# Four ring slots of split expert rows, each at its own byte distance from the normed tokens

## The chip, the cores and the metric

One NeuronCore of a Trainium2 chip runs the whole kernel. The metric is device time in microseconds, from three executions: 2307.98, 2313.6 and 2319.12, median 2313.6 us. The kernel is one layer of an encoder applied to 512 tokens, all in 32-bit floats.

## The reference, cut to what matters

```python
# D_MODEL = 1024, 512 tokens, 128 x 128 = 16384 experts, 8 heads, 16 experts chosen per head
def peer_ffn(x, w_query, sub_keys, expert_u, expert_v):
    qry = (t @ w_query).reshape(nt, PEER_HEADS, 2, PEER_QDIM // 2)
    s = jnp.einsum('thzd,hzkd->thzk', qry, sub_keys)
    top_s, top_i = lax.top_k(s, PEER_TOPK)
    ...
    def block(args):
        act = jax.nn.gelu(jnp.einsum('td,thkd->thk', tb, expert_u[ib]), approximate=False)
        wts = act * gb
        return jnp.einsum('thk,thkd->td', wts, expert_v[ib])
# layer: h += mixers(RMSNorm(h)); h += peer_ffn(RMSNorm(h)); h += sigmoid(RMSNorm(h) W_g) * (p W_p); RMSNorm(h)
```

Before and after the expert layer the block computes two sequence mixers (a state space scan and a gated delta rule) and a gated projection. Only the expert layer's first half is touched.

## The kernel before, in words

The kernel computes the expert layer densely: for all 16384 experts the products of their first rows (`expert_u`) with all 512 tokens, a gelu, and then the weighted sum of second rows (`expert_v`). Products of 32-bit floats are made of three matmuls. Each operand is split into a high part, rounded to the type float32r, and the remainder, the low part; `products` (L174 to L183) issues for each of 8 k tiles high x high (L180), high x low (L181) and low x high (L182), all into one PSUM bank. The first operand of a matmul is the stationary tile, 128 x 128 here, loaded by an instruction of its own (PEld in the profile); the second is the moving one, 128 x 512, which streams through.

The **up stage** is `up_stage`. `expert_u` comes in 128 blocks of 128 experts, 512 KB each. A ring of four slots (`RING`) holds them: SyncE loads block j into slot j mod 4 of `u`, ScalarE's `split` writes the high part `uh` (L1931), VectorE's `low_part` writes the remainder `ul` (L1755), TensorE makes the block's 24 matmuls with `uh` and `ul` as stationary tiles and the normed tokens `m.nh`, `m.nl` (`n_high`, `n_low`) as moving ones, ScalarE writes the gelu (L1943), and SyncE stores it. Semaphores keep each of these in order; SyncE, ScalarE and TensorE's order is that of the blocks. Beside it VectorE searches the largest key scores and computes gates, its low parts placed between the steps by a planned pace (`PACE`, `LEAD`), and GpSimd scatters gates (L1912). At the end of the up stage the **down stage** starts, with its own products (L2391 to L2393) of `w` (stationary) and `v` (moving).

Addresses. `Region.take` lays tiles one behind the other, sizes rounded up to 32 bytes. Before `h`, the constants take 8704 bytes, which is 34 x 256; `h`, `n_high` and `n_low` follow, 16 KB each. The regions begin at 57.25, 73.25, 89.25, 169.25 KB and the like, all multiples of 256 bytes. So `n_high`, `n_low`, `u`, `uh`, `ul`, and the stationary and moving tiles of the down stage all begin at the same remainder modulo 256. An exception is in the first stage: `column_strip` has 135 columns (540 bytes, rounded to 544), and `row_selectors` lies behind it, 32 bytes off that remainder. The strip is itself read as a stationary tile from column 7 down to column 0 (L517), once for each of 8 heads, so from 28 down to 0 bytes off; the group that begins at 84.7 us is the first of two rounds, so the one at 105.05 us reads from column 4 on (16 bytes), that at 124.50 us from column 1 (4 bytes), and that at 130.82 us from column 0.

In the second stage some matmuls (L872) have as moving operand a slice that is broadcast: four columns of `decay_high` or `decay_low`, each repeated 128 times. In the first stage 24 matmuls have a stationary tile of only 64 columns (`w_small_high`, `w_small_low`).

Of the kernel before, what the change touches and what calls it, by code (L numbers as in the profile page):

```python
# [7 lines left out]
ACT = mybir.ActivationFunctionType  # L8
AX = mybir.AxisListType
F32 = mybir.dt.float32  # L10
F32R = mybir.dt.float32r
U32 = mybir.dt.uint32

P = 128
# [5 lines left out]
D = 1024  # L20
KT = D // P
# [12 lines left out]
DENSE = 3  # L34
TD = DENSE * P
PICK = T // P - DENSE


SQUARES = ["eye", "ones", "le", "ge", "lt", "gt"] + [f"lvl{b}" for b in (1, 2, 4, 8, 16, 32, 64)] + ["iota"]
# [61 lines left out]
class Region:  # L101
# [6 lines left out]
    def take(self, name, shape, dt=F32):  # L108
        size = 4 * int(np.prod(shape[1:]))
        size += -size % 32  # L110
        assert self.at + size <= self.end, (name, self.at + size - self.end)
        t = self.nc.alloc_sbuf_tensor_at(f"{name}_sb", shape, dt, offset=self.at)
        self.at += size
        return t


def bits32(x):

    return x.bitcast(F32)
# [8 lines left out]
AT_XT, AT_OG, AT_CH, AT_WORK, AT_END = 57.25, 73.25, 89.25, 169.25, 222.5  # L128
AT_SCORES = 57.25
KB_DOWN = 56  # L130
# [43 lines left out]
def products(pe, out, stationary, moving, ready=lambda k: None):  # L174


    n = len(stationary)
    for k, ((ah, al), (bh, bl)) in enumerate(zip(stationary, moving)):
        ready(k)
        pe.matmul(out, ah, bh, start=k == 0, stop=False)  # L180
        pe.matmul(out, ah, bl, start=False, stop=False)  # L181
        last = pe.matmul(out, al, bh, start=False, stop=k == n - 1)  # L182
    return last  # L183
# [1351 lines left out]
def expert_stages(nc, m):  # L1535

    g_dense = m.g_dense
    a_dense = nc.dram_tensor("a_dense", (PEER_K, P, T), F32, kind="Internal").ap()
    m.scores = m.region(AT_SCORES, AT_SCORES + 32).take("key_scores", [P, TT, NHZ, PEER_K])
    sel = m.region(AT_SCORES, AT_SCORES + KB_SELECTED)  # L1540
    m.v_row, m.a_at = sel.take("chosen_expert", [P, PICK, HK], U32), sel.take("chosen_gelu_at", [P, PICK, HK], U32)
    m.v_gate = sel.take("chosen_gate", [P, PICK, HK])
    down = DownLoads(nc, m, g_dense, a_dense)
    down_stage(nc, m, down, g_dense, a_dense)
    end_stage(nc, m)
# [157 lines left out]
def up_stage(nc, m, g_dense, a_dense, down, opening, merge):  # L1703
# [4 lines left out]
    RING = 4  # L1708
# [14 lines left out]
    PLACED = {head: n + 1 for n, head in enumerate(HEADS)}  # L1723
    r = m.region(AT_SCORES + 32, AT_END - KB_DOWN)
    take = lambda name, shape, dt=F32: r.take(f"up_{name}", shape, dt)
    u, uh, ul = take("u", [P, RING, KT, P]), take("u_high", [P, RING, KT, P], F32R), take("u_low", [P, RING, KT, P], F32R)
    av = take("gelu", [P, RING, T])
    spare = take("spare", [P, NHZ * PEER_K])
    top_v, top_i, top_f = take("top_v", [P, NHZ, TOPK]), take("top_i", [P, NHZ, TOPK], U32), take("top_f", [P, NHZ, TOPK])
# [10 lines left out]
    high, low, prod, gelu = sem("u_high_done"), sem("u_low_done"), sem("products"), sem("gelu_done")  # L1740
# [6 lines left out]
    def vector(dve):  # L1747
# [4 lines left out]
        def low_part():  # L1752
            j, n = split[0], split[0] % RING
            dve.wait_ge(high, j + 1)
            dve.tensor_tensor(ul[:, n, :, :], u[:, n, :, :], bits32(uh[:, n, :, :]), ALU.subtract).then_inc(low, 1)  # L1755
            split[0] += 1

        def spent(us):

            split[1] += us  # L1760
            if split[1] >= PACE and split[0] < PEER_K:
                split[1] -= PACE
                low_part()
# [19 lines left out]
        for n in range(2):  # L1783
            low_part()
        for c, (tt, h0, h1) in enumerate(ORDER):
# [46 lines left out]
            if tt < DENSE:  # L1832
                dve.tensor_copy(place[:, tt, ks], at_f[:, ks])
                for h in range(h0, h1):

                    before = slice(0, (h + 1) * TOPK)
                    for q in range(TOPK):
                        k = h * TOPK + q
# [11 lines left out]
        for n in range(split[0], PEER_K):  # L1850
            low_part()
            if VALUES_AT + RING <= n < VALUES_AT + RING + DOWN_J - 1:
                opening.value_low(dve, n - VALUES_AT - RING)
            if n == PEER_K - RING:
                dve.wait_ge(low, n + 1)
                opening.value_low(dve, DOWN_J - 1)
            if n == WEIGHED_AT:
                opening.weigh(dve)
# [66 lines left out]
    def scalar(act):  # L1925
        act.sem_inc(gelu, RING)

        def split(j):
            n = j % RING
            act.wait_ge(u_in[n], 16 * (j // RING + 1))  # L1930
            act.activation(uh[:, n, :, :], u[:, n, :, :], ACT.Copy).then_inc(high, 1)  # L1931

        query.act(act, split)
        for j in range(PEER_K):
            for c in range(len(ORDER)):
                if j == max(exp_at[c] - RING, 0):
                    gate = gates_of(*ORDER[c])
                    act.wait_ge(maxed, c + 1)
                    act.activation(gate, gate, ACT.Exp).then_inc(exped, 1)
            n = j % RING  # L1940
            act.wait_ge(prod, j + 1)
            act.wait_ge(a_stored[n], 16 * (j // RING + 1))
            act.activation(av[:, n, :], m.ps[:, n, :], ACT.Gelu).then_inc(gelu, 1)  # L1943
            if j + RING < PEER_K:
                split(j + RING)
            if VALUES_AT <= j < VALUES_AT + DOWN_J:
                assert max(exp_at) - RING < VALUES_AT
                if j == VALUES_AT:
                    opening.values_loaded(act)
                opening.value_high(act, j - VALUES_AT)  # L1950
            if j in (WEIGHTS_AT, WEIGHTS_AT + 1):
                for n in range(DOWN_J // 2):
                    opening.weight_high(act, (j - WEIGHTS_AT) * (DOWN_J // 2) + n)

    def tensor(pe):
        query.pe(pe)
        query.bank_free(pe, 8 + RING - 1)
        with pe.Fori(0, BLOCKS) as i:
            for n in range(RING):
                pe.wait_ge(low, i * RING + (n + 1))  # L1960
                pe.wait_ge(gelu, i * RING + (n + 1))
                products(pe, m.ps[:, n, :], [(uh[:, n, k, :], ul[:, n, k, :]) for k in range(KT)],
                         [(m.nh[:, k, :], m.nl[:, k, :]) for k in range(KT)]).then_inc(prod, 1)

    return UpStage(vector, sync, gpsimd, scalar, tensor, gelu, prod, a_stored, stored, 16 * (BLOCKS + 1), selected, UNITS)


# [60 lines left out]
def down_stage(nc, m, down, g_dense, a_dense):  # L2028
# [6 lines left out]
    r = m.region(AT_SCORES + KB_SELECTED, AT_END - KB_DOWN)  # L2035
    take = lambda name, shape, dt=F32: r.take(f"down_{name}", shape, dt)
# [3 lines left out]
        vh[b], vl[b] = (take(f"v{b}_{x}", [P, JB, D], F32R) for x in ("high", "low"))  # L2040
    wh[1], wl[1] = (take(f"w1_{x}", [P, JB, TD], F32R) for x in ("high", "low"))
    picked, w4 = take("picked_gelu", [P, PICK, HK]), take("picked_weights", [P, 2, PICK, JB])
    r = m.region(AT_SCORES + 80, AT_END - KB_DOWN)
    wp = take("w_ple_proj", [P, 2, KP, CW])
    wh[0], wl[0] = (take(f"w0_{x}", [P, JB, TD], F32R) for x in ("high", "low"))
    pT, odd = take("p_t", [P, KP, T]), take("odd_rows_sum", [P, PICK, D])
    sums = lambda u: (m.h[:, DENSE + u, :], odd[:, u, :])
# [32 lines left out]
    opening = FirstBlock(down, vh, vl, wh, wl, v_high, v_low, weighed, w_high, w_low)  # L2080
    merge = merge_programs(m)
    up = up_stage(nc, m, g_dense, a_dense, down, opening, merge)
    with nc.Block() as block:

# [33 lines left out]
        def _(pool):  # L2118
            def picks(n):
                for u in range(PICK):  # L2120
                    for k in range(n * JB, (n + 1) * JB):
                        at = bass.IndirectOffsetOnAxis(ap=m.a_at[:, u, k:k + 1], axis=0)
                        pool.indirect_dma_start(picked[:, u, k:k + 1], None, gelus, at).then_inc(gelu_in[n % 2], 16)  # L2123

            def rows(n):
                for u in range(PICK):
                    for q in range(JB):
                        c = (n * PICK + u) * JB + q
                        s = c % ROW_SLOTS
                        if c >= ROW_SLOTS:  # L2130
                            pool.wait_ge(taken, c - ROW_SLOTS + 3)
                        at = bass.IndirectOffsetOnAxis(ap=m.v_row[:, u, n * JB + q:n * JB + q + 1], axis=0)
                        pool.indirect_dma_start(m.rows[:, s, :], None, experts, at).then_inc(row_in[s], 16)  # L2133
# [393 lines left out]
```

## Time and profile before

| | |
|---|---|
| median of three executions | 2313.6 us |
| profiled execution, time | 2303.6 us |
| profiled execution, span | 2301.7 us |
| TensorE matmuls busy | 2246.4 us, 98% |
| VectorE / ScalarE / GpSimd busy | 1489.4 / 909.0 / 1098.3 us |
| up stage | about 1010 to 1707 us |
| down stage | about 1707 to 2231 us |

The span is that of the instructions of the core, the time that of the whole execution. Matmuls overlap in the profile, each being listed for 389 ns while the next starts earlier, so the distance of two starts tells the rate and the duration does not. PEclk is the share of the full TensorE clock (2.4 GHz) that was granted.

### The profile page before, as it was taken

What the parts mean: (1) busy time and instruction counts of PE and PEld (TensorE: products, weight loads), DVE (VectorE), ACT (ScalarE), POOL (GpSimd) and SP (SyncE); (2) the same over time, 40 slices, a digit from 0 to 9 for tenths busy, and PEclk for the clock granted to TensorE, in tenths of its full rate; (3) what the DMA queues carried; (4) which work ended last, traced back from release to release, by engine and by line L of the source; (5) the groups of instructions that cost most, each with busy time, mean ns of one, the idle gap of its engine ahead of it and who ended that gap; (6) DMA issues with size and microseconds to landing.
All of it is one profiled execution on the core that took longest, in us unless ns stands there. A gap on an engine that the chain in (4) does not pass through costs nothing.

```text
span 2301.7 us, 31020 instructions
## 1 busy us (share of the span) xinstructions
PE 2246.4 (98%) x10876; PEld 1873.3 (81%) x10876; DVE 1489.4 (65%) x3500; ACT 909.0 (39%) x1449; POOL 1098.3 (48%) x885
## 2 busy tenths in 40 slices
PE   8999899899989999999999999999999999999998
PEld 6787788788888888888888888888888888888885
DVE  4544566567654353068888888883239887878783
ACT  6454465344443333243333333333323333333343
POOL 3433232445424333426666666666527766555600
PEclk9999999999999999999999999999999999999999
DMA  4222011254424332234444444446478999999940
GB/s 170 81 84 75 27 56 47 95 181 160 133 75 149 110 110 110 73 98 141 151 140 149 143 146 147 142 151 228 161 251 330 388 373 364 345 362 346 362 171 37
DMA packets 160321, 394.71 MB, mean 171 GB/s; under 512 B 27376, under 2 KB 93168, under 8 KB 149872
## 3 DMA queue, kind: packets, MB, share of 16 engines
q1 hardware_dynamic: 125424, 326.32, 40.8%
q0 software_dynamic: 34816, 67.41, 8.0%
q8 instruction: 38, 0.62, 0.1%
q14 instruction: 43, 0.35, 0.1%
HBM read 328.45 MB, written 65.21 MB: 171 GB/s over the span
## 4 chain that ended last, share of the span: by engine, by line
PE 68%; DVE 1%; ACT 1%; DMA 1%; issue 0%; POOL 0%; DVEq 0%; POOLq 0%
PE ps L1331 13%; PE ps L182 11%; PE ps L180 11%; PE ps L181 11%; PE ps L2391 7%; PE ps L2393 7%; PE ps L2392 7%; PE ps L1664 1%; PE ps L2443 1%; DMA down_picked_gelu_sb<-a_dense,chosen_gelu_at_sb 0%; DMA a_dense<-up_gelu_sb 0%; POOL down_picked_gelu_sb L2123 0%; PE ps L1414 0%; PE ps L2421 0%; ACT ffn_norm_scaled_sb L1555 0%
## 5 line engine op out<-in xcount | busy, mean ns | idle before, releaser
L1912 POOL DMA_INDIRECT g_dense<-up_gates_summed_sb,up_gate_at_sb x384 | 415.5, 1082 | 265.5 <-issue 222.0
L180 PE MATMUL ps<-n_high_sb,up_u_high_sb 128*128 128x512 f32 x1024 | 398.4, 389 | 0.0
L182 PE MATMUL ps<-n_high_sb,up_u_low_sb 128*128 128x512 f32 x1024 | 398.4, 389 | 0.0
L181 PE MATMUL ps<-n_low_sb,up_u_high_sb 128*128 128x512 f32 x1024 | 398.3, 389 | 0.0
L2391 PE MATMUL ps<-down_v_high_sb,down_w_high_sb 128*128 128x512 f32 x768 | 298.9, 389 | 0.6 <-DVE down_w_low_sb L2167 0.6
L2393 PE MATMUL ps<-down_v_high_sb,down_w_low_sb 128*128 128x512 f32 x768 | 298.8, 389 | 0.0
L2392 PE MATMUL ps<-down_v_low_sb,down_w_high_sb 128*128 128x512 f32 x768 | 298.8, 389 | 0.0
L1755 DVE TENSOR_TENSOR up_u_low_sb<-up_u_sb,up_u_high_sb 128x1024 fp32r<-128x1024 f32 x128 | 156.3, 1222 | 143.6 <-ACT up_u_high_sb L1931 143.2
L2311 ACT ACTIVATE down_v_high_sb<-down_v_sb 128x1024 fp32r<-128x1024 f32 x120 | 125.8, 1048 | 309.5 <-PE ps L2393 292.5
L1943 ACT ACTIVATE up_gelu_sb<-ps 128x512 f32<-128x512 f32 x128 | 76.5, 598 | 406.3 <-PE ps L182 406.2
L2133 POOL DMA_INDIRECT expert_rows_sb<-expert_v,chosen_expert_sb x128 | 157.0, 1227 | 158.5 <-DVE h_sb L2183 59.2
L182 PEld LDWEIGHTS ps<-n_high_sb,up_u_low_sb 128*128 128x128 f32 x1024 | 192.2, 188 | 40.0
L181 PEld LDWEIGHTS ps<-n_low_sb,up_u_high_sb 128*128 128x128 f32 x1024 | 192.2, 188 | 39.9
L180 PEld LDWEIGHTS ps<-n_high_sb,up_u_high_sb 128*128 128x128 f32 x1024 | 192.2, 188 | 39.8
L2165 DVE TENSOR_TENSOR down_v_low_sb<-down_v_sb,down_v_high_sb 128x1024 fp32r<-128x1024 f32 x124 | 151.3, 1220 | 84.4 <-ACT down_v_high_sb L2311 70.5
L2123 POOL DMA_INDIRECT down_picked_gelu_sb<-a_dense,chosen_gelu_at_sb x128 | 148.3, 1159 | 72.2 <-issue 71.4
L2391 PEld LDWEIGHTS ps<-down_v_high_sb,down_w_high_sb 128*128 128x128 f32 x768 | 144.1, 188 | 30.8 <-DVE down_v_low_sb L2165 1.0
L2393 PEld LDWEIGHTS ps<-down_v_high_sb,down_w_low_sb 128*128 128x128 f32 x768 | 144.1, 188 | 30.0
L2392 PEld LDWEIGHTS ps<-down_v_low_sb,down_w_high_sb 128*128 128x128 f32 x768 | 144.1, 188 | 29.9
L683 DVE SCALAR_TENSOR_TENSOR channels_sb<-ps,column_params_sb,channels_sb 128x510 f32<-128x510 f32 (+1 forms) x120 | 89.3, 747 | 117.5 <-ACT channels_sb L587 114.6
L460 POOL TENSOR_TENSOR w_low_sb<-w_slots_sb,w_high_sb 128x2048 fp32r<-128x2048 f32 x19 | 87.5, 4605 | 142.8 <-ACT w_high_sb L545 142.8
L1294 POOL TENSOR_TENSOR merge_low_sb<-merge_slots_sb,merge_high_sb 128x2048 fp32r<-128x2048 f32 x18 | 83.8, 4657 | 147.7 <-ACT merge_high_sb L1289 147.7
(360 smaller groups left out, 4616.0 us busy)
## 6 DMA issues: line engine op xcount, KB each, us to landing
up_u_sb<-expert_u SPq DMA_DIRECT2D x128, 512.0 KB, 3.9
down_v_sb<-expert_v SPq DMA_DIRECT2D x32, 2048.0 KB, 12.0
a_dense<-up_gelu_sb SPq DMA_DIRECT2D x128, 256.0 KB, 2.2
g_dense<-nought_sb SPq DMA_DIRECT2D x8, 3072.0 KB, 11.2
down_gelu_sb<-a_dense SPq DMA_DIRECT2D x32, 768.0 KB, 4.8
down_gates_sb<-g_dense SPq DMA_DIRECT2D x32, 768.0 KB, 6.3
w_slots_sb<-w_conv SPq DMA_DIRECT2D x19, 1024.0 KB, 4.8
query_slots_sb<-peer_query SPq DMA_DIRECT2D x8, 1024.0 KB, 6.0
```

Of the source, the lines that this page charges most:

```text
L180: pe.matmul(out, ah, bh, start=k == 0, stop=False)
L181: pe.matmul(out, ah, bl, start=False, stop=False)
L182: last = pe.matmul(out, al, bh, start=False, stop=k == n - 1)
L1331: last = pe.matmul(m.ps[:, banks + f, :], a[u], b[v], start=kt == 0 and n == 0, stop=kt == KT - 1 and n == 2)
L1755: dve.tensor_tensor(ul[:, n, :, :], u[:, n, :, :], bits32(uh[:, n, :, :]), ALU.subtract).then_inc(low, 1)
L1912: pool.indirect_dma_start(cells, at, summed[:, tt, k:k + 1], None).then_inc(stored[tt], 16)
L2123: pool.indirect_dma_start(picked[:, u, k:k + 1], None, gelus, at).then_inc(gelu_in[n % 2], 16)
L2133: pool.indirect_dma_start(m.rows[:, s, :], None, experts, at).then_inc(row_in[s], 16)
L2165: dve.tensor_tensor(vl[b][:, j, :], v[:, b, j, :], bits32(vh[b][:, j, :]), ALU.subtract).then_inc(v_low, 1)
L2391: pe.matmul(m.ps[:, q, :], wh[b][:, j, t], vh[b][:, j, c], start=start, stop=False)
L2392: pe.matmul(m.ps[:, q, :], wh[b][:, j, t], vl[b][:, j, c], start=False, stop=False)
L2393: return pe.matmul(m.ps[:, q, :], wl[b][:, j, t], vh[b][:, j, c], start=False, stop=stop)
```

## The change

The two tiles for high and low parts, each four slots of 4096 bytes per partition, become one tile `parts`, in which slot n's high part begins at float `U_AT[n]` and its low part 1024 floats behind. `U_AT` is 4, 2113, 4176 and 6240 floats, that is 16, 8452, 16704 and 24960 bytes: 16, 4, 64 and 128 bytes modulo 256. `parts` begins where `uh` began. It is 384 bytes longer than the two tiles were, so the tiles behind it move by 384 bytes, and the region of the down stage that begins behind it by 512 bytes.

```diff
+U_AT = (4, 2113, 4176, 6240)
...
-    u, uh, ul = take("u", [P, RING, KT, P]), take("u_high", [P, RING, KT, P], F32R), take("u_low", [P, RING, KT, P], F32R)
+    u, parts = take("u", [P, RING, KT, P]), take("u_parts", [P, U_AT[-1] + 2 * D], F32R)
+    uh, ul = ([parts[:, at + x:at + x + D].rearrange("p (k i) -> p k i", i=P) for at in U_AT] for x in (0, D))
...
-            dve.tensor_tensor(ul[:, n, :, :], u[:, n, :, :], bits32(uh[:, n, :, :]), ALU.subtract).then_inc(low, 1)
+            dve.tensor_tensor(ul[n], u[:, n, :, :], bits32(uh[n]), ALU.subtract).then_inc(low, 1)
...
-            act.activation(uh[:, n, :, :], u[:, n, :, :], ACT.Copy).then_inc(high, 1)
+            act.activation(uh[n], u[:, n, :, :], ACT.Copy).then_inc(high, 1)
...
-                products(pe, m.ps[:, n, :], [(uh[:, n, k, :], ul[:, n, k, :]) for k in range(KT)],
+                products(pe, m.ps[:, n, :], [(uh[n][:, k, :], ul[n][:, k, :]) for k in range(KT)],
...
-    r = m.region(AT_SCORES + 80, AT_END - KB_DOWN)
+    r = m.region(AT_SCORES + 80.5, AT_END - KB_DOWN)
```

## Rows read from the trace of the kernel before

**Rows 1.** The page, engines: busy us, share of the span, instructions.
```profile
PE 2246.4 (98%) x10876; PEld 1873.3 (81%) x10876; DVE 1489.4 (65%) x3500; ACT 909.0 (39%) x1449; POOL 1098.3 (48%) x885
```

**Rows 2.** Busy time by stretch: up stage, down stage.
```profile
core 0: us, PE busy (x) PEld busy (x) DVE busy (x) ACT busy (x) POOL busy (x), PEclk, DMA share, GB/s
...
1010.00:1707.00 697.00, 697.00 (x3079) 577.18 (x3079) 512.92 (x1980) 248.67 (x313) 416.47 (x385) 1.00 0.48 156
1707.00:2231.00 524.00, 523.37 (x2315) 433.13 (x2314) 430.69 (x548) 183.39 (x265) 305.32 (x256) 1.00 0.92 346
```

**Rows 3.** Waits from 1010 to 1706 us, longest first.
```profile
engine line waited for: us in total, times, longest us
ACT up_gelu_sb L1943 <- PE ps L182: 401.3, 115, 4.8
POOL g_dense L1912 <- issue: 222.0, 381, 5.7
DVE up_u_low_sb L1755 <- ACT up_u_high_sb L1931: 143.2, 81, 8.6
```

**Rows 4.** Timeline of TensorE, opening of the up stage.
```profile
start us, us, engine line op out<-in xcount [idle before <-releaser]
...
1010.60 0.39 PE L181 MATMUL ps<-n_low_sb,up_u_high_sb 128*128 128x512 f32 x1
...
1011.06 0.40 PE L180 MATMUL ps<-n_high_sb,up_u_high_sb 128*128 128x512 f32 x1
1011.30 0.39 PE L181 MATMUL ps<-n_low_sb,up_u_high_sb 128*128 128x512 f32 x1
1011.52 0.39 PE L182 MATMUL ps<-n_high_sb,up_u_low_sb 128*128 128x512 f32 x1
...
1012.68 0.39 PE L181 MATMUL ps<-n_low_sb,up_u_high_sb 128*128 128x512 f32 x1
```

**Rows 5.** Timeline of TensorE, last matmul of the up stage.
```profile
1706.51 0.39 PE L182 MATMUL ps<-n_high_sb,up_u_low_sb 128*128 128x512 f32 x1
```

**Rows 6.** Groups, weight loads of the up stage: busy us, mean ns.
```profile
L180 PEld LDWEIGHTS ps<-n_high_sb,up_u_high_sb 128*128 128x128 f32 x1024 | 192.2, 188 | 39.8
```

**Rows 7.** Timeline of TensorE, second stage, around two broadcast moving operands.
```profile
295.77 0.39 PE L872 MATMUL ps<-decay_steps_high_sb,ssd_masks_sb 128*128 128x512 f32 x1
296.00 0.39 PE L872 MATMUL ps<-decay_steps_low_sb,ssd_masks_sb 128*128 128x512 f32 x1
296.23 0.38 PE L872 MATMUL ps<-decay_high_sb,ssd_masks_sb 128*128 128x512 f32 x1
296.44 0.38 PE L872 MATMUL ps<-decay_low_sb,ssd_masks_sb 128*128 128x512 f32 x1
296.66 0.39 PE L872 MATMUL ps<-decay_steps_high_sb,ssd_masks_sb 128*128 128x512 f32 x1
```

**Rows 8.** Timeline of TensorE, first of 24 narrow stationary tiles, and the matmul behind them.
```profile
27.70 0.40 PE L180 MATMUL ps<-n_high_sb,w_small_high_sb 128*64 128x512 f32 x1
...
33.22 0.39 PE L180 MATMUL ps<-n_high_sb,w_high_sb 128*128 128x512 f32 x1
```

**Rows 9.** Timeline of TensorE, four matmuls with the row selectors.
```profile
265.86 0.40 PE L182 MATMUL ps<-n_high_sb,w_low_sb 128*128 128x512 f32 x1
266.09 0.39 PE L492 MATMUL ps<-norms_high_sb,row_selectors_sb 128*128 128x512 f32 x1
266.32 0.39 PE L492 MATMUL ps<-norms_low_sb,row_selectors_sb 128*128 128x512 f32 x1
266.55 0.40 PE L492 MATMUL ps<-norms_high_sb,row_selectors_sb 128*128 128x512 f32 x1
266.79 0.40 PE L492 MATMUL ps<-norms_low_sb,row_selectors_sb 128*128 128x512 f32 x1
```

**Rows 10.** Timeline of TensorE, strip read 16, 4 and 0 bytes off.
```profile
104.82 0.39 PE L182 MATMUL ps<-n_high_sb,w_low_sb 128*128 128x512 f32 x1
105.05 1.02 PE L517 MATMUL ps<-squares_of_sb,column_strip_sb 128*128 128x512 f32 x2
...
124.26 0.40 PE L182 MATMUL ps<-n_high_sb,w_low_sb 128*128 128x512 f32 x1
124.50 1.02 PE L517 MATMUL ps<-squares_of_sb,column_strip_sb 128*128 128x512 f32 x2
...
130.59 0.39 PE L182 MATMUL ps<-n_high_sb,w_low_sb 128*128 128x512 f32 x1
130.82 1.02 PE L517 MATMUL ps<-squares_of_sb,column_strip_sb 128*128 128x512 f32 x2
```

**Rows 11.** One line's instructions, the two splits: min/median/max ns.
```profile
L1931 ACT ACTIVATE up_u_high_sb<-up_u_sb x128: 1047/1052/1062, 995.8 to 1686.8; 128x1024 fp32r<-128x1024 f32 x128
...
L1755 DVE TENSOR_TENSOR up_u_low_sb<-up_u_sb,up_u_high_sb x128: 1203/1226/1275, 1001.0 to 1688.6; 128x1024 fp32r<-128x1024 f32 x128
```

**Rows 12.** The page, DMA issues: KB each, median us to landing.
```profile
a_dense<-up_gelu_sb SPq DMA_DIRECT2D x128, 256.0 KB, 2.2
```

**Rows 13.** The chain that ended last, end of the up stage.
```profile
1706.67 0.24 PE ps L182
1706.93 0.61 ACT up_gelu_sb L1943
1707.56 5.07 DMA a_dense<-up_gelu_sb
```

## The prediction

> **What bounds the kernel now.** I read the page's engine table first: TensorE's matmuls cover 98% of the span, no other engine more than 65% [rows 1]. The table by stretch then says where: in the stretch from 1010 to 1707 us, where the changed tiles are read, TensorE is busy for all of 697 us at the full granted clock (1.00, its 2.4 GHz level), while VectorE works 513 us, GpSimd 416 us and the DMA queues 48% of the time [rows 2]. The waits of that stretch show nobody for whom TensorE waits: ScalarE waits 401 us for TensorE's products, and VectorE's `up_u_low` waits only for ScalarE's split [rows 3]. So a product of the up stage starts when the last one lets it, and the time of this stage is 3072 matmuls by the distance between two starts. The column of durations (389 ns) is of no use for that, as neighbours overlap; the distance is read from start times.
>
> At the opening of the stage the starts are 0.22 to 0.24 us apart: the nine steps from 1010.60 to 1012.68 take 2.08 us, 231.1 ns each [rows 4]. From 1012.68 to the last one at 1706.51, 3061 steps, they take 693.83 us, which is 226.67 ns each [rows 4, 5]. The reader is to see two things: a matmul of the same shape has more than one price, and after some nine of them the stream settles on one that never changes again, through 128 changes of slot. At 2.4 GHz 512 columns need 213.3 ns, so the settled matmul carries 13.3 ns of something else.
>
> **What that something is.** While a matmul streams its moving rows, the next one's stationary tile is loaded (the PEld rows of each line, 188 ns each) [rows 6]. Four places of the trace show that the surplus hangs on how these two reads of SBUF meet. First, where the moving operand is one column repeated 128 times (the third and fourth matmul of [rows 7], `decay_high` and `decay_low`), two steps take 0.43 us, 215 ns each: with almost nothing read on the moving side, the surplus is nearly gone though a tile is loaded all the same. Second, in the 24 products with a stationary tile of 64 columns, from 27.70 to 33.22 us, a step takes 5.52 / 24 = 230.0 ns, and the stream never settles [rows 8]. Third, `row_selectors` lies behind a strip of 135 columns (544 bytes), so it begins 32 bytes off the remainder modulo 256 that all other operands share; the four steps during which it is loaded, from 265.86 to 266.79, take 232.5 ns each, out of a stream that had been settled, and none of the four is a settled one [rows 9]. Fourth, the strip itself is read from 28 down to 0 bytes off: the step that loads it is 0.24 us at 4 bytes off, and 0.23 at 16 and at 0 bytes off [rows 10]; printed to 10 ns that is weak, but it is the only row with two of the four new distances. Every settled stretch of this kernel has both operands at one remainder modulo 256 (the addresses follow from the list of tiles).
>
> The Trainium skill (TensorE: Matmul & The Clock Gate, "Step-by-step: what each phase is for") says otherwise: the engine has two independent SBUF read ports, and loading the next weights does not take bandwidth from the running matmul. By it the sum below would be nothing; the 215 against 226.67 ns speak against it, and it becomes a rival. The same page ("Wait — 56ns, not 53.3ns?") gives 215.7 ns from start to start for 512 columns; the trace has that only in the rows with the repeated column.
>
> **The change part by part.**
> (1) *The products.* No instruction is added or removed: 128 blocks of 24 matmuls remain. What changes is the distance of the stationary tiles (`uh`, `ul`) from `n_high` and `n_low`: 0 modulo 256 for all before, now 16, 4, 64 and 128 bytes for slots 0 to 3. Inside a slot `ul` lies 4096 bytes behind `uh` and tile k 512 bytes behind tile k-1, so the distance modulo 256 stays through its 24 matmuls. Not one of the four distances is measured for a stream in this trace. The bounds: below, 215 ns [rows 7], (215 - 226.67) x 3072 = -35.8 us; above, 0.24 us, the longest printed step of [rows 4], +13.3 x 3072 = +41 us. Between them I take the price of a stream that has not settled, since the nearest rows (32 bytes off, and the short load) are of that kind: 231.1 ns, with 230.0 and 232.5 as its own ends. That is 4.44 ns x 3072 = **+13.6 us**, ends +10.2 and +17.9 us.
> (2) *The splits.* `activation` writes `uh` (1052 ns) and `tensor_tensor` reads it and writes `ul` (1226 ns), at new addresses [rows 11]. One of each per block of 24 x 226.67 = 5440 ns: even twice as long they would be hidden behind products four slots deep. Nothing. Without that cover it would be 128 times the growth, but no row shows any growth.
> (3) *The tiles behind.* The gelu, the gates and the search tiles move up 384 bytes, `w_ple_proj`, the first weight pair, `p_t` and the sums 512 bytes. The down stage's stationary tiles `w0` move by a multiple of 256 against `v0`, so its 2304 products keep 226.67 ns; the gelu's store (2.2 us on the queue) is hidden behind the next products [rows 12]. `w_ple_proj` and `p_t`, which meet in the last projections, move by the same 512 bytes. Nothing.
> (4) *What follows the up stage.* The last gelu, its store (5.07 us) and the gathers behind it start later by the same amount and run beside the first down blocks as before [rows 13]. A slower up stage gives GpSimd's scatters and VectorE more time; a faster one would still leave VectorE 184 us of slack. No queue gets work, no wait is added.
> Sum: +13.6 us. The profiled execution has a span of 2301.7 and a time of 2303.6 us, 10 us under the median of the runs, 2313.6; the surplus per matmul does not hang on that, so I add it to the median: 2313.6 + 13.6 = **2327.2 us** (on the profiled execution 2317.2).
>
> **Rivals.**
> (B) *Distances of 64 and 128 settle, 16 and 4 do not.* [rows 9] say nothing of multiples of 64, and [rows 10] set 4 bytes apart from 16. Then 1536 x 4.44 = 6.8 us, and 32 times a stream that must settle again on entering slot 2, 9 x 4.44 = 40 ns, 1.3 us: +8.1 us, 2321.7.
> (C) *The change does nothing for the time*: the ports are apart, or each slot settles on 226.67 anyway. 0 to 128 x 40 ns = 5.1 us, 2313.6 to 2318.7. For it: 128 settled slot changes in [rows 5]. Against it: [rows 7] and [rows 9]. This is the case of the skill's rule of two ports.
> (D) *Faster.* The load of the stationary tile falls between the moving reads at some distance, and the surplus falls to that of [rows 7]. It needs the place where the reads meet to be set by the address alone. With all four slots -35.8 us (2277.8); with two, -17.9 us (2295.7); it decides the sign from two slots on, if the other two lose less. Against it: both measured departures from distance 0 or from the full load cost time.
> (E) *Dearer than unsettled.* Slots 0 and 1, whose distances are below a multiple of 64 bytes, take the longest step, 240 ns, on every matmul and the others 231.1: 1536 x 13.3 + 1536 x 4.44 = +27.3 us, 2340.9. The Trainium skill (SBUF — State Buffer, "Specifications (TRN2)") says that SBUF lines are 16 bytes and each crossing costs; by it the slot 4 bytes off, whose 512-byte rows touch one line more, is the dearest. [rows 10] point the same way.
>
> **How the numbers follow.** Forecast 0.42, B 0.18, C 0.17, D 0.11, E 0.12. 0.5% is 11.6 us, about what a measurement of this kernel can tell from no change. Slower: nearly all of the forecast (its low end, 10.2, is just inside), E, and a little of B: 0.38 + 0.12 + 0.02 = 0.52. Same: the rest of the forecast, B, C, a little of D: 0.38. Faster: 0.10. The range leaves out most of D and the far end of E: from 2306 (case C, with runs scattering from 2308 to 2319) to 2342. The forecast's own range is 2323.8 to 2331.5.
>
> **What would show it.** In the profile after, the starts of the up stage must be read slot by slot: 24 steps each, slot n every fourth block. My step is right if the four means lie between 230.0 and 232.5 and the up stage takes about 711 us instead of 697. B is right if slots 2 and 3 end at 226.67, C if all do, D if any lies under 226. The down stage must still step at 226.67 and take 524 us; if it does not, part 3 is wrong. TensorE must still wait for nobody in the up stage. What would make the forecast wrong is a distance at which the stream settles on another price, above or below, for which no row exists.

## The result and the profile after

The changed kernel takes 2323.75 us (median of 7, 2321.69 to 2324.29), the kernel before beside it 2307.98 us (median of 7). The ratio is 1.0069, 95% interval 1.0054 to 1.0084: slower by 0.7%, some 16 us. The forecast was 13.6 us slower.

The page's table of engines and the table by stretch, of the kernel after, answer to [rows 1] and [rows 2]:

```profile
PE 2266.7 (98%) x10876; PEld 1876.0 (81%) x10876; DVE 1488.6 (64%) x3500; ACT 909.0 (39%) x1449; POOL 1102.0 (47%) x885
```

```profile
1010.00:1725.00 715.00, 715.00 (x3087) 578.32 (x3086) 515.77 (x1989) 251.47 (x315) 423.95 (x385) 1.00 0.46 151
1725.00:2250.00 525.00, 525.00 (x2321) 434.74 (x2321) 429.43 (x546) 183.41 (x265) 301.70 (x256) 1.00 0.92 347
```

The counts are the same, TensorE is busy for the whole up stage at a granted clock of 1.00, and every other engine has its old busy time within 4 us. Where the time went is read from TensorE's timeline. Two rows are the first matmul of the up stage and the first of the down stage; the five between are the first matmuls of five blocks in a row, in slots 0, 1, 2, 3 and 0:

```profile
1012.66 0.48 PE L181 MATMUL ps<-n_high_sb,up_u_parts_sb 128*128 128x512 f32 x1
...
1236.21 0.40 PE L181 MATMUL ps<-n_high_sb,up_u_parts_sb 128*128 128x512 f32 x1
1241.81 0.40 PE L181 MATMUL ps<-n_high_sb,up_u_parts_sb 128*128 128x512 f32 x1
1247.39 0.39 PE L181 MATMUL ps<-n_high_sb,up_u_parts_sb 128*128 128x512 f32 x1
1252.98 0.39 PE L181 MATMUL ps<-n_high_sb,up_u_parts_sb 128*128 128x512 f32 x1
1258.56 0.40 PE L181 MATMUL ps<-n_high_sb,up_u_parts_sb 128*128 128x512 f32 x1
...
1727.84 0.39 PE L2393 MATMUL ps<-down_v_high_sb,down_w_high_sb 128*128 128x512 f32 x1
```

The 3072 matmuls of the stage take 1727.84 - 1012.66 = 715.2 us, 232.8 ns each, where they took 696.4 us (1010.28 to 1706.73, the first matmul behind [rows 5]), 226.7 ns each: +18.7 us. A block of 24 takes 5.58 to 5.60 us instead of 5.44. As means over the 31 rounds after the first, slot 0 (16 bytes) steps at 233.2 ns, slot 1 (4 bytes) at 232.4, slot 2 (64 bytes) at 233.1, slot 3 (128 bytes) at 232.4. No slot comes back to 226.67 ns, and the four differ by less than 1 ns.

That is not to say that they are unsettled. In slot 2 the block that begins at 1247.39 us runs evenly; here is every sixth matmul of it, so that six steps lie between two rows:

```profile
1248.79 0.39 PE L181 MATMUL ps<-n_high_sb,up_u_parts_sb 128*128 128x512 f32 x1
...
1250.19 0.39 PE L181 MATMUL ps<-n_high_sb,up_u_parts_sb 128*128 128x512 f32 x1
...
1251.59 0.39 PE L181 MATMUL ps<-n_high_sb,up_u_parts_sb 128*128 128x512 f32 x1
```

Six steps take 1.40 us each time, 233.3 ns a step, where six settled ones at distance 0 take 1.36 us. In the other three slots the steps are uneven but repeat in a fixed order: slot 0 every six steps (1400 ns together), slots 1 and 3 every seven (1626.7 ns). Each slot has a steady state of its own, and a block is that state and the change from one slot to the next.

The profiled execution has a span of 2322.0 us against 2301.7, 20.3 more. 18.7 of it is the up stage. It began 2.4 us later (1012.66 against 1010.28), which is not the change's: that start lies anywhere from 1010.6 to 1013.8 us in the other profiles in which only tiles of the up and down stages differ. The down stage gave back 0.9 us.

The two splits and the waits of the stage, after, answer to [rows 11] and [rows 3]:

```profile
L1933 ACT ACTIVATE up_u_parts_sb<-up_u_sb x128: 1048/1052/1065, 998.1 to 1707.3; 128x1024 fp32r<-128x1024 f32 x128
...
L1757 DVE TENSOR_TENSOR up_u_parts_sb<-up_u_sb,up_u_parts_sb x128: 1204/1226/1282, 1003.3 to 1709.0; 128x1024 fp32r<-128x1024 f32 x128
```

```profile
ACT up_gelu_sb L1945 <- PE ps L183: 264.7, 76, 5.0
POOL g_dense L1914 <- issue: 223.1, 381, 5.7
DVE up_u_parts_sb L1757 <- ACT up_u_parts_sb L1933: 131.1, 65, 7.8
```

The medians of the two splits are unchanged to the nanosecond, with one slot 4 bytes off among them, and nobody appears for whom TensorE waits.

### The profile page after: what moved, and what is told of

Its sections match the earlier page's. It is cut to its first block, busy times and chain, and to the rows that moved or that the text cites. A ratio compares the mean times of both kernels' runs of the same rounds, so it can differ in the third digit from the quotient of the medians.

```text
span 2322.0 us, 31020 instructions
## 1 busy us (share of the span) xinstructions
PE 2266.7 (98%) x10876; PEld 1876.0 (81%) x10876; DVE 1488.6 (64%) x3500; ACT 909.0 (39%) x1449; POOL 1102.0 (47%) x885
## 4 chain that ended last, share of the span: by engine, by line
PE 69%; DVE 1%; ACT 1%; issue 0%; DVEq 0%
PE ps L1332 13%; PE ps L181 11%; PE ps L183 11%; PE ps L182 11%; PE ps L2393 8%; PE ps L2395 7%; PE ps L2394 7%; PE ps L1665 1%; PE ps L2445 1%; PE ps L1415 0%; PE ps L2423 0%; ACT ffn_norm_scaled_sb L1556 0%; DVE h_sb L1375 0%; PE ps L1598 0%; ACT merge_high_sb L1290 0%
## 5 line engine op out<-in xcount | busy, mean ns | idle before, releaser
L1914 POOL DMA_INDIRECT g_dense<-up_gates_summed_sb,up_gate_at_sb x384 | 423.0, 1102 | 266.4 <-issue 223.1
L181 PE MATMUL ps<-n_high_sb,up_u_parts_sb 128*128 128x512 f32 x1024 | 404.7, 395 | 0.0
L182 PE MATMUL ps<-n_low_sb,up_u_parts_sb 128*128 128x512 f32 x1024 | 403.9, 394 | 0.0
L183 PE MATMUL ps<-n_high_sb,up_u_parts_sb 128*128 128x512 f32 x1024 | 403.7, 394 | 0.0
L1757 DVE TENSOR_TENSOR up_u_parts_sb<-up_u_sb,up_u_parts_sb 128x1024 fp32r<-128x1024 f32 x128 | 156.4, 1223 | 159.3 <-ACT up_u_parts_sb L1933 131.1
L183 PEld LDWEIGHTS ps<-n_high_sb,up_u_parts_sb 128*128 128x128 f32 x1024 | 193.4, 189 | 46.5
L182 PEld LDWEIGHTS ps<-n_low_sb,up_u_parts_sb 128*128 128x128 f32 x1024 | 192.1, 188 | 45.9
L181 PEld LDWEIGHTS ps<-n_high_sb,up_u_parts_sb 128*128 128x128 f32 x1024 | 192.4, 188 | 44.8
```

The lines of the kernel that those rows point to most:

```text
L1757: dve.tensor_tensor(ul[n], u[:, n, :, :], bits32(uh[n]), ALU.subtract).then_inc(low, 1)
L1914: pool.indirect_dma_start(cells, at, summed[:, tt, k:k + 1], None).then_inc(stored[tt], 16)
```

## The experiments

Each kernel below is the changed one with another `U_AT`, and what else its diff shows. Distances are bytes modulo 256 between the stationary tiles of a slot and the normed tokens. Where five rows are shown, they are the first matmuls of five blocks in a row, slots 0 to 3 and 0 again, as above; a block's time divided by 24 is the price of a step. at_zero and all_128 were run several times; each of the others was run once and is read by the starts in its trace, not by its total.

**at_zero: the new layout, all distances 0.**

```diff
-U_AT = (4, 2113, 4176, 6240)
+U_AT = (0, 2048, 4096, 6144)
```

> Theory 1 (the byte distance between stationary tile and moving tokens, modulo 256, sets the price): the one tile for all parts is kept, with its moved tiles behind it, but all four slots lie at distance 0. The up stage steps at 226.67 ns in every slot again and takes 696.4 us; ratio to the kernel before 0.998 to 1.002. Theory 2 (the new layout of tiles, not the distance, costs the time): it stays near 715 us and ratio 1.007.

```profile
1229.53 0.39 PE L181 MATMUL ps<-n_high_sb,up_u_parts_sb 128*128 128x512 f32 x1
1234.97 0.39 PE L181 MATMUL ps<-n_high_sb,up_u_parts_sb 128*128 128x512 f32 x1
1240.41 0.39 PE L181 MATMUL ps<-n_high_sb,up_u_parts_sb 128*128 128x512 f32 x1
1245.85 0.39 PE L181 MATMUL ps<-n_high_sb,up_u_parts_sb 128*128 128x512 f32 x1
1251.29 0.39 PE L181 MATMUL ps<-n_high_sb,up_u_parts_sb 128*128 128x512 f32 x1
```

5.44 us a block, 226.67 ns a step, in every slot; up stage 696.7 us; ratio to the kernel before 1.0003 (0.9986 to 1.0019). The one tile, and the tiles moved behind it, cost nothing that shows: the whole loss of the up stage is the distance.

**all_128: all distances 128.**

```diff
-U_AT = (4, 2113, 4176, 6240)
+U_AT = (32, 2080, 4128, 6176)
```

> All four slots at distance 128. Theory 1: no slot settles on 226.67; all four step at 232.4 ns as slot 3 does in the changed kernel (7 steps of 1626.7 ns in turn), up stage 714 us, ratio 1.0075. Theory 3 (it is the change of distance from slot to slot that keeps the stream from settling): it settles on 226.67 within nine steps and stays there for all 128 blocks, 696.5 us, ratio 1.000.

```profile
1236.60 0.39 PE L181 MATMUL ps<-n_high_sb,up_u_parts_sb 128*128 128x512 f32 x1
...
1258.90 0.40 PE L181 MATMUL ps<-n_high_sb,up_u_parts_sb 128*128 128x512 f32 x1
```

The two rows are four blocks apart, first matmuls in slot 0. Four blocks take 22.30 us, 232.3 ns a step; the mean of every slot over 31 rounds is 232.4; up stage 714.0 us, ratio 1.0060 (1.0037 to 1.0084). With one distance through all 3072 matmuls the stream never comes back to 226.67 ns; its steps repeat every seven, 1626.7 ns together. So it is not the change from slot to slot that makes it dearer.

**both_128: tiles and tokens moved together.**

```diff
-U_AT = (4, 2113, 4176, 6240)
+U_AT = (32, 2080, 4128, 6176)
...
-    r.take("beside_256", [P, 32])
+    r.take("beside_256", [P, 64])
```

> All four slots 128 bytes on, as in all_128, but 128 bytes more stand ahead of h, so n_high and n_low lie 128 bytes on too: distance 0 in the up stage, 128 in the first stage and the query products. If the distance of the two operands counts: up stage 696.5 us at 226.67 ns, first stage and query slower. If the stationary tile's own address counts: up stage 714 us as in all_128, the first stage unchanged.

```profile
1238.88 0.39 PE L181 MATMUL ps<-n_high_sb,up_u_parts_sb 128*128 128x512 f32 x1
1244.32 0.39 PE L181 MATMUL ps<-n_high_sb,up_u_parts_sb 128*128 128x512 f32 x1
1249.76 0.39 PE L181 MATMUL ps<-n_high_sb,up_u_parts_sb 128*128 128x512 f32 x1
```

The up stage is back at 226.67 ns and 697.3 us, with the same tiles at the same addresses as in all_128. What counts is how the two operands lie to each other, not where either lies. That the remainder is to be taken modulo 256, and not 512, shows in the kernel before: the addresses put the up stage's tiles 256 bytes off `n_high` modulo 512 and the down stage's two operands 0 bytes off each other, and both stages step at 226.67 ns. The other side of the experiment shows in the groups of the first stage and of the query products, whose stationary tiles were not moved: their mean duration rises from 389 to 391 ns (403 in one group) to 395 or 396 (407), and the up stage begins at 1020.3 us, 6 to 10 us later than in the others. The groups of the query, in this kernel:

```profile
L1332 PE MATMUL ps<-n_high_sb,query_high_sb 128*128 128x512 f32 x128 | 50.6, 396 | 0.9 <-DVE n_low_sb L1591 0.9
```

Their starts are 237.7 and 229.0 ns apart in turn, 233.3 on average, though the distance is 128 bytes as in all_128, where a step takes 232.4. So the distance is most of the price, but not all of it.

**A scan of distances.** Four kernels, scan_mid, scan_high, scan_48 and scan_176 (in this order below), give each slot another distance.

```diff
-U_AT = (4, 2113, 4176, 6240)
+U_AT = (8, 2072, 4136, 6192)
...
+U_AT = (2, 2104, 4156, 6206)
...
+U_AT = (12, 2068, 4124, 6180)
...
+U_AT = (5, 2092, 4148, 6207)
```

> Slots at distances 32, 96, 160 and 192. Theory 1 with no distance but 0 being kind: all four between 232.0 and 233.5 ns, up stage about 715 us. A rival, a distance that settles on another whole multiple of 6.67 ns (220.0 or 213.3): one slot well under 226. The row selectors of the first stage (32 bytes off, 232.5 ns over four steps) say 232 to 233 for slot 0.

> Slots at distances 8, 224, 240 and 248, that is up to 32 bytes short of 256. Theory 1 as above: 232.0 to 233.5 ns in all. Rival (only the size of the offset from the nearest multiple of 256 matters, and small ones are kind): slots 0 and 3, 8 bytes off on either side, near 226.67 and the middle ones dearer.

> Slots at distances 48, 80, 112 and 144. Of the 13 distances measured, all but 0 cost 228.3 to 233.9 ns, and 192 and 240 were the cheapest of them. The four new ones are expected between 228.3 and 233.9; the rival that this is a search for a better place wants one at 220.0 or 224.4 ns.

> Slots at distances 20, 176, 208 and 252. Expected between 228.3 and 233.9 ns; 252, 4 bytes short of 256, near the 232.4 of 4 if a tile off the 16-byte grid pays for the grid, near 226.67 if only nearness to 0 counts. 20 and 252 off the 16-byte grid are expected no cheaper than 16 and 240.

The timeline of scan_high, whose slots lie at 8, 224, 240 and 248 bytes:

```profile
1235.85 0.39 PE L181 MATMUL ps<-n_high_sb,up_u_parts_sb 128*128 128x512 f32 x1
1241.39 0.40 PE L181 MATMUL ps<-n_high_sb,up_u_parts_sb 128*128 128x512 f32 x1
1246.99 0.40 PE L181 MATMUL ps<-n_high_sb,up_u_parts_sb 128*128 128x512 f32 x1
1252.49 0.40 PE L181 MATMUL ps<-n_high_sb,up_u_parts_sb 128*128 128x512 f32 x1
1258.09 0.39 PE L181 MATMUL ps<-n_high_sb,up_u_parts_sb 128*128 128x512 f32 x1
```

The blocks take 5.54, 5.60, 5.50 and 5.60 us. Read in this way, with each slot's commonest block divided by 24 (for 128 bytes that of all_128):

| distance, bytes | ns a step | distance | ns a step | distance | ns a step |
|---|---|---|---|---|---|
| 0 | 226.7 | 64 | 233.1 | 176 | 230.2 |
| 4 | 232.3 | 80 | 231.8 | 192 | 229.6 |
| 8 | 230.8 | 96 | 233.9 | 208 | 231.7 |
| 16 | 233.2 | 112 | 233.3 | 224 | 233.5 |
| 20 | 233.2 | 128 | 232.1 | 240 | 229.3 |
| 32 | 233.3 | 144 | 233.2 | 248 | 233.4 |
| 48 | 233.2 | 160 | 233.5 | 252 | 233.6 |

Of 21 distances none is under 226.7, and the nearest to it is 2.6 ns above (1.7 ns, 228.3 against 226.7, if the change of slot is left out and only the steady part of the block is taken). Two expectations named too narrow a range: 192 (229.6), 8 (230.8) and 240 (229.3) are cheaper than 232.0 ns, and 96 (233.9) is dearer than 233.5. 252 is neither near 4 nor near 0; size and sign of the offset order nothing. For the 16 distances of the scan this is one profile each, but there the block of a slot repeats to 1 ns in nearly all rounds. A block holds the change of slot too: 128 bytes read 232.1 to 232.9 ns in the kernels that have them, while the steady steps between are 232.4 in each. The whole kernels took 2321.6, 2321.7, 2323.4 and 2319.8 us once each, all above the kernel before on their chips (2306.4 and 2306.8).

**low_128: only the remainders displaced.** The high parts of the slots lie together at distance 0, the low parts behind them at 128.

```diff
-U_AT = (4, 2113, 4176, 6240)
+U_AT = (0, 1024, 2048, 3072)
+LOW_AT = 4096 + 32
...
-    uh, ul = ([parts[:, at + x:at + x + D].rearrange("p (k i) -> p k i", i=P) for at in U_AT] for x in (0, D))
+    uh, ul = ([parts[:, at + x:at + x + D].rearrange("p (k i) -> p k i", i=P) for at in U_AT] for x in (0, LOW_AT))
```

> Only the low parts lie 128 bytes off, the high ones at distance 0, so one load in three is displaced. If each displaced load costs its own surplus of 5.7 ns: 226.67 + 5.7 / 3 = 228.6 ns. If one displaced load in three is enough to keep the stream from settling: 230 to 232.4 ns, up stage 707 to 714 us.

```profile
1235.81 0.39 PE L182 MATMUL ps<-n_high_sb,up_u_parts_sb 128*128 128x512 f32 x1
1236.03 0.40 PE L183 MATMUL ps<-n_low_sb,up_u_parts_sb 128*128 128x512 f32 x1
1236.27 0.40 PE L184 MATMUL ps<-n_high_sb,up_u_parts_sb 128*128 128x512 f32 x1
1236.50 0.39 PE L182 MATMUL ps<-n_high_sb,up_u_parts_sb 128*128 128x512 f32 x1
```

With the added line the three matmuls stand at L182 (high x high), L183 (high x low) and L184 (low x high), and while one runs the stationary tile of the next is loaded. Three steps in turn, of 226.7, 232.5 and 234.2 ns in the means of their positions: 231.1 ns on average, up stage 710.1 us. The step of L182, under which a tile at distance 0 is loaded, is a settled one. That of L183, under which the displaced tile is loaded, is 5.8 ns longer. But the longest is the third, under which an undisplaced tile is loaded again. So after a displaced load both the step beside it and the one behind it are longer, and one such load in three does most of the harm of three in three (4.4 of 5.7 ns a step).

**one_128: three slots at 0, one at 128.**

```diff
-U_AT = (4, 2113, 4176, 6240)
+U_AT = (0, 2048, 4096, 6176)
```

> Slots 0 to 2 at distance 0, slot 3 at 128. By case B of the prediction slot 3 steps at 232.4 ns and slot 0 needs some nine steps (40 ns) to settle again, slots 1 and 2 stay at 226.67: 32 x (137 + 40) = 5.7 us, up stage 702 us. If the stream does not settle again within a slot, slots 0 to 2 are over 226.67 as well and the stage takes over 705 us.

The first four matmuls of a block in slot 0, behind a block in slot 3:

```profile
1234.48 0.39 PE L181 MATMUL ps<-n_high_sb,up_u_parts_sb 128*128 128x512 f32 x1
1234.71 0.40 PE L182 MATMUL ps<-n_low_sb,up_u_parts_sb 128*128 128x512 f32 x1
1234.94 0.39 PE L183 MATMUL ps<-n_high_sb,up_u_parts_sb 128*128 128x512 f32 x1
1235.17 0.39 PE L181 MATMUL ps<-n_high_sb,up_u_parts_sb 128*128 128x512 f32 x1
```

The stream is back at 226.67 ns after three steps, which cost 12 ns together (blocks of 5452 ns in slot 0, 5440 in slot 1), not the 40 ns that the prediction took for case B. Slot 3 steps at 232.9 ns, its change of slot included. The stage takes 703.7 us; 1.9 us of it are two single blocks in slot 2 with waits that no other round has.

**repeat: next to no reading on the moving side.** The products of the up stage use four columns of tokens, each 128 times, and so are not those of the layer. Distances 0, 4, 64 and 128.

```diff
-U_AT = (4, 2113, 4176, 6240)
+U_AT = (0, 2049, 4112, 6176)
...
-                         [(m.nh[:, k, :], m.nl[:, k, :]) for k in range(KT)]).then_inc(prod, 1)
+                         [tuple(x[:, k, 0:4].unsqueeze(2).broadcast_to([P, 4, P]) for x in (m.nh, m.nl)) for k in range(KT)]).then_inc(prod, 1)
```

> Slots at distances 0, 4, 64 and 128; the moving operand of the up products is four columns, each repeated 128 times, instead of 512 columns, so the products are not those of the layer, the load of the stationary tile is as before. If the surplus is the meeting of two reads of SBUF: 215 to 216 ns in all four slots, up stage near 662 us, no difference between distances. If loading a tile off the remainder costs time by itself: slots 1 to 3 still 5 to 6 ns over slot 0.

```profile
1219.96 0.38 PE L181 MATMUL ps<-n_high_sb,up_u_parts_sb 128*128 128x512 f32 x1
1225.14 0.38 PE L181 MATMUL ps<-n_high_sb,up_u_parts_sb 128*128 128x512 f32 x1
1230.33 0.38 PE L181 MATMUL ps<-n_high_sb,up_u_parts_sb 128*128 128x512 f32 x1
1235.51 0.38 PE L181 MATMUL ps<-n_high_sb,up_u_parts_sb 128*128 128x512 f32 x1
1240.68 0.38 PE L181 MATMUL ps<-n_high_sb,up_u_parts_sb 128*128 128x512 f32 x1
```

5.18 us a block, 215.8 ns a step, in all four slots. A tile off the remainder costs nothing by itself, at 4 bytes either. But the stage took 686.1 us, not 662. Its waits, and the granted clock behind the longest of them, from the table by stretch:

```profile
DVE down_gelu_sb L1997 <- DMA down_gates_sb<-g_dense: 34.5, 1, 34.5
PE ps L181 <- DVE up_u_parts_sb L1757: 19.8, 1, 19.8
```

```profile
1685.00:1692.00 7.00, 6.61 (x17) 5.35 (x18) 5.22 (x10) 2.11 (x5) 0.00 (x0) 0.55 0.82 286
```

VectorE waits for the gates, which come when GpSimd has scattered them (last scatter 1675.2 us), and has the last low parts behind that wait; TensorE then stood for 19.8 us and ran at its 1.2 GHz level afterwards, 427 ns a step. So at 3072 x 10.8 = 33 us less of TensorE's work the stage gave back 10 us: the wait on the scatters took most of the rest. My 662 us left it out.

**quarter_four_times and repeat_load: which reads.** Distances as in repeat; again the products are not those of the layer. In the first the moving operand is its first 128 columns four times over; in the second the stationary tile is one column 128 times, the moving operand whole.

```diff
-                         [(m.nh[:, k, :], m.nl[:, k, :]) for k in range(KT)]).then_inc(prod, 1)
+                         [tuple(x[:, k, 0:P].unsqueeze(1).broadcast_to([P, 4, P]) for x in (m.nh, m.nl)) for k in range(KT)]).then_inc(prod, 1)
```

```diff
-                products(pe, m.ps[:, n, :], [(uh[n][:, k, :], ul[n][:, k, :]) for k in range(KT)],
+                products(pe, m.ps[:, n, :], [tuple(x[:, k, 0:1].broadcast_to([P, P]) for x in (uh[n], ul[n])) for k in range(KT)],
```

> Slots at distances 0, 4, 64 and 128; the moving operand of the up products is the first 128 columns in sequence, four times over, so the products are not those of the layer. Each column is a new element again, unlike in the run repeat, but only 512 bytes are touched. If it is the reading in sequence that meets the load: the prices of the full operand, 226.67 ns at distance 0 and 232 to 233.5 at the others. If it takes the full 2048 bytes: less than that, down to 215.8 ns.

> Slots at distances 0, 4, 64 and 128 with the full 512 moving columns, but the stationary tile of the up products is one column repeated 128 times, so the products are not those of the layer. If the surplus is the meeting of the two reads, and either side may be thinned: near 215.8 ns in all four slots, as with the repeated moving columns. If the moving read alone carries the surplus (512 columns in sequence cost more than a repeated one, whatever is loaded): 226 ns and more.

The first matmuls of blocks in a row, first of quarter_four_times, then of repeat_load (slots 0 to 3):

```profile
1233.61 0.39 PE L181 MATMUL ps<-n_high_sb,up_u_parts_sb 128*128 128x512 f32 x1
1239.07 0.39 PE L181 MATMUL ps<-n_high_sb,up_u_parts_sb 128*128 128x512 f32 x1
1244.64 0.40 PE L181 MATMUL ps<-n_high_sb,up_u_parts_sb 128*128 128x512 f32 x1
1250.24 0.39 PE L181 MATMUL ps<-n_high_sb,up_u_parts_sb 128*128 128x512 f32 x1
1255.81 0.39 PE L181 MATMUL ps<-n_high_sb,up_u_parts_sb 128*128 128x512 f32 x1
```

```profile
1234.61 0.40 PE L181 MATMUL ps<-n_high_sb,up_u_parts_sb 128*128 128x512 f32 x1
1240.17 0.40 PE L181 MATMUL ps<-n_high_sb,up_u_parts_sb 128*128 128x512 f32 x1
1245.73 0.40 PE L181 MATMUL ps<-n_high_sb,up_u_parts_sb 128*128 128x512 f32 x1
1251.29 0.40 PE L181 MATMUL ps<-n_high_sb,up_u_parts_sb 128*128 128x512 f32 x1
```

With 128 columns in sequence, four times, the blocks take 5.46, 5.57, 5.60 and 5.57 us (227.2, 232.3, 233.3 and 232.2 ns a step in the means): the prices of the whole operand. A new element with every column is what matters, not the 2048 bytes. With one repeated stationary column the step is 231.7 ns in all four slots: the distance no longer counts, but the surplus stays, and distance 0 has lost its advantage. So thinning the moving side takes the surplus away, thinning the stationary side does not. One thing more stands in this trace: the stage's second block, from 1017.84 to 1023.33 us, steps at 228.9 ns and the first hardly differs, while the same slots at the same addresses step at 231.7 from the third block on. The addresses alone do not fix the price; what ran before counts too.

## Why the prediction was right, and where its size was off

*What bounds the kernel.* Right. The up stage grew by 18.7 us with TensorE busy throughout and waited for by others only. One remark on my reading: I called the column of durations of no use. Starts are the surer reading, but the mean duration followed too, from 389 to 394 or 395 ns, and in both_128 it was the quickest way to see which groups had been hit.

*Part 1, the price of a step.* The direction held: no slot steps at 226.67 ns any longer, and the distance is why (at_zero). The reason given for the price did not. I took the four slots for streams that have not settled; they do settle, within a few steps, each on a dearer price of its own, a single step of 233.3 ns in slot 2 and a round of six or seven steps in the others. That is what the last sentence of the prediction named as its weak point. [Rows 8], which I called never settled, are such a round as well: 236, 229, 224, 227, 234 and 230 ns, four times over. So it is in part luck that the mean of nine steps on the way to settling came out near four steady prices that it has nothing to do with. By my own sign, four means between 230.0 and 232.5 ns and a stage of about 711 us, two slots pass and two (233.2 and 233.1) do not, and the stage took 715.2. The size was off as follows. I took 231.1 ns, the mean of the nine steps of [rows 4]; measured were 232.8, so the term is 6.1 ns x 3072 = 18.7 us in the profiles and not 4.44 x 3072 = 13.6. That is outside even the ends that I gave the term (10.2 to 17.9 us), by 0.8 us. The better row was there: [rows 9], 232.5 ns, the only stretch of several displaced loads in a row, and I used it as the upper end alone. A distance of 32 bytes measured 233.3 in its own stream. [Rows 10], which I called weak, give one step for each distance and misled: they put 4 bytes above 16, and the streams put 16 (233.2) above 4 (232.3).

*Parts 2 to 4.* Right: at_zero, which has all of them and no distance, is at 1.0003; the splits kept their durations, the down stage its step (525 us in its stretch against 524), and no wait was added.

*The sum.* 2327.2 us was forecast by adding to the median of three runs, 2313.6. Seven runs put the kernel before at 2307.98, so the forecast time is 3.5 us too high while its difference is 2 us too small against the measured ratio (1.0069 x 2307.98 = 2323.9, +15.9).

*The rivals.* B is out: 64 and 128 do not settle on 226.67, and its 40 ns for coming back are 12. C in both forms is out: the step grows in all four slots. That also bears on the rule of the Trainium skill (TensorE: Matmul & The Clock Gate, "Step-by-step: what each phase is for") that loading the next weights takes nothing from the running matmul: for these float32r matmuls the measurement says otherwise, as the same tiles at the same addresses cost 226.7 or 232.4 ns by where the moving operand lies (both_128 against all_128). D is out for these four and for 16 other distances. E is out: the slot 4 bytes off, whose rows touch one line of 16 bytes more, is not dearer than that at 128 (232.4 both). The penalty of a crossed line, which the Trainium skill states (SBUF — State Buffer, "Specifications (TRN2)"), shows in no difference here.

*What stays open.* Shown are two things: the price hangs on how the operands lie to each other (all_128 and both_128), and it needs a moving operand that brings a new element with every column (repeat and quarter_four_times). That the two reads meet in SBUF is the reading that fits both; how they would be served is not shown: repeat_load has next to nothing to read on the stationary side and still pays 231.7 ns, and the order of the 21 prices follows no rule that I can name. No kernel here loads nothing at all beside a full moving operand, so the price of that operand alone is not measured.

## What to carry to other kernels

When a stage is a stream of matmuls, read the distance of two starts, in several places, before anything else: here a matmul of one shape cost 215.8, 226.7 or 233 ns a step, with no wait between the steps. Keep stationary and moving operands at one remainder modulo 256 bytes, and look after tiles with an odd size that stand ahead of others (`column_strip` does it in this kernel); the 2304 such matmuls of the down stage, at the 6.1 ns a step of the up stage, would lose some 14 us, an estimate that no run tests. And take the price of a new state from the rows that are in that state, even if they are four, not from the many that are near it. Before calling a stream unsettled, look whether its steps repeat.

## What the runs showed of the hardware that was not expected

A stream of these matmuls falls into a cycle, and the cycles have lengths in common. At distance 0 it is one step of 226.67 ns. In low_128 it is three steps: the stage, 710.1 us for 3072 matmuls with an opening step of 0.31 us, gives 693.4 ns for three. In repeat_load it is four steps, 232.5, 230.8, 234.2 and 229.2 ns by their positions, 926.7 together. At 248 bytes it is one step of 233.3 ns. All are whole multiples of 6.67 ns: 34, 104, 139 and 35. The other slots do the same once the few steps behind a change of slot are past: six steps of 1400.0 ns at 16 bytes (210 times 6.67), seven of 1626.7 at 4 and 128 (244), five of 1153.3 at 8 (173), three of 686.7 at 192 (103), four of 913.3 at 240 (137), four of 920.0 at 176 (138), seven of 1640.0 at 96 (246). In repeat, where the moving side reads next to nothing, the single step of 215.8 ns is not a multiple. The reads seem to be served on a grid of that length; that is a reading of the numbers, and no run tests it.
